# Differential attention: the eight score blocks of a head in one TensorE visit, and all masks ahead of the next head's raw queries

**Profile.** How to read it: one execution, slowest core, us unless ns; L and a number is a source line. 1 busy time by engine, 2 the same in 40 slices (tenths; PEclk the granted TensorE clock), 3 DMA queues, 4 the chain that set the end, 5 groups by cost and what they waited for, 6 DMA issues and landing times.

```text
span 2215.6 us, 32419 instructions
## 1 busy us (share of the span) xinstructions
PE 2203.4 (99%) x13130; PEld 1910.7 (86%) x13130; DVE 1624.1 (73%) x2428; ACT 1141.1 (52%) x1843; POOL 0.2 (0%) x4
## 2 busy tenths in 40 slices
PE   9999999999999999999999999999999999999999
PEld 7777899999778999998899888998987767898997
DVE  5755978787676969697777796776764777786774
ACT  5755644444475634355534563543555886543542
POOL 0000000000000000000000000000000000000000
PEclk9999999999999999999999999999999999999999
DMA  4222223232322223232311222222232112232222
GB/s 153 79 86 77 95 96 110 90 115 70 108 94 83 96 96 104 97 115 67 130 66 59 79 106 101 96 99 106 78 126 76 58 58 76 96 112 98 96 92 99
DMA packets 37300, 206.94 MB, mean 93 GB/s; under 512 B 4256, under 2 KB 4768, under 8 KB 17824
## 3 DMA queue, kind: packets, MB, share of 16 engines
q1 hardware_dynamic: 34560, 199.17, 25.6%
q10 hardware_dynamic: 2592, 5.70, 0.8%
HBM read 202.76 MB, written 2.10 MB: 92 GB/s over the span
## 4 chain that ended last, share of the span: by engine, by line
PE 93%; DVE 4%; ACT 2%; issue 1%; DMA 0%; ACTq 0%; DVEq 0%
PE ps L985 30%; PE ps L346 18%; PE ps L348 18%; PE ps L347 18%; PE ps L1508 2%; PE ps L2708 1%; PE ps L1563 1%; PE ps L1532 1%; DVE low_w L422 1%; PE ps L2239 1%; PE ps L1558 1%; ACT high_w L401 1%; PE ps L2727 1%; PE ps L1524 1%; PE ps L1214 1%
## 5 line engine op out<-in xcount | busy, mean ns | idle before, releaser
L422 DVE TENSOR_TENSOR low_w<-raw_w,high_w 128x2048 fp32r<-128x2048 f32 (+4 forms) x211 | 420.2, 1993 | 101.5 <-ACT high_w L401 101.3
L401 ACT ACTIVATE high_w<-raw_w 128x2048 fp32r<-128x2048 f32 (+4 forms) x211 | 352.1, 1670 | 147.7 <-DMA raw_w<-in_w_m_dn 93.8
L346 PE MATMUL ps<-ffn_hidh,high_w 128*128 128x512 f32 x864 | 336.6, 390 | 0.1
L347 PE MATMUL ps<-ffn_hidl,high_w 128*128 128x512 f32 x864 | 336.3, 389 | 0.0
L348 PE MATMUL ps<-ffn_hidh,low_w 128*128 128x512 f32 x864 | 336.1, 389 | 0.0
L985 PE MATMUL ps<-forms_th,forms_s 128*128 128x256 f32 x816 | 231.0, 283 | 1.9 <-ACT forms_kept L1031 1.9
L985 PE MATMUL ps<-xh,high_w 128*128 128x256 f32 x816 | 230.9, 283 | 0.0
L985 PE MATMUL ps<-xl,high_w 128*128 128x256 f32 x816 | 230.9, 283 | 0.0
L985 PE MATMUL ps<-xh,low_w 128*128 128x256 f32 x816 | 230.9, 283 | 0.0
L985 PE MATMUL ps<-forms_th,form_lows_s 128*128 128x256 f32 x816 | 230.9, 283 | 0.0
L985 PE MATMUL ps<-form_lows_t,forms_s 128*128 128x256 f32 x816 | 230.9, 283 | 0.0
(11 more groups left out here) (348 smaller groups left out, 4552.2 us busy)
## 6 DMA issues: line engine op xcount, KB each, us to landing
raw_w<-in_w_f_gu SPq DMA_DIRECT2D x44, 1024.0 KB, 4.8
raw_w<-in_w_m_up SPq DMA_DIRECT2D x32, 1024.0 KB, 4.8
raw_w<-in_w_m_dn SPq DMA_DIRECT2D x24, 1024.0 KB, 4.8
raw_w<-in_w_f_dn SPq DMA_DIRECT2D x8, 1024.0 KB, 4.8
raw_w<-in_w_m_dn SPq DMA_DIRECT2D x16, 512.0 KB, 3.4
raw_w<-in_w_b_qk SPq DMA_DIRECT2D x8, 1024.0 KB, 4.8
raw_w<-in_w_f_dn SPq DMA_DIRECT2D x8, 896.0 KB, 4.6
raw_w<-in_w_f_dn SPq DMA_DIRECT2D x16, 448.0 KB, 3.2
```

The source lines that it names most:

```text
L346: pe.matmul(out, sh, mh, start=start, stop=False)
L347: pe.matmul(out, sh, ml, start=False, stop=False)
L401: act.activation(wh[slot][:, 0:elems], raw[slot][:, 0:elems], ACT.Copy).then_inc(w_rounded, 1)
L422: dve.tensor_tensor(wl[slot][:, 0:elems], raw[slot][:, 0:elems], wh[slot][:, 0:elems].bitcast(F32), ALU.subtract).then_inc(w_split, 1)
```

**Starting point.**

| | before |
|---|---|
| time, median of 3 runs | 2218.23 us (2218.13 to 2219.28) |
| span of the profiled execution, by which all its times below go | 2215.6 us |
| TensorE matmuls busy | 2203.4 us (99%) |
| VectorE busy | 1624.1 us (73%) |
| ScalarE busy | 1141.1 us (52%) |
| granted TensorE clock, mean | 1.000 |
| chain that ended last | PE 93%, DVE 4%, ACT 2%, issue 1% |

**Task.**

```python
def diff_mixer(xn, k, v, w_q, q_gain, lam_params, head_gain, w_out, lambda_init):
    q = rms_norm((xn @ w_q).reshape(B, S, DIFF_HEADS, 2, DIFF_DH), q_gain) * (DIFF_DH ** -0.5)
    lam = ...
    def attend(args):                      # a block of 128 queries
        q_blk, bi = args
        s = jnp.einsum('bhcqd,bhckd->bhcqk', q_blk, k).astype(jnp.float32)
        s = jnp.where(kpos[None, :] <= qpos[:, None], s, -jnp.inf)
        p = jax.nn.softmax(s, axis=-1)
        a = p[:, :, 0] - lam * p[:, :, 1]
        return jnp.einsum('bhqk,bhkv->bhqv', a.astype(v.dtype), v)
    o = lax.map(attend, (qb, jnp.arange(nq)))
    o = rms_norm(o, head_gain) * (1.0 - lambda_init)
    return o.reshape(B, S, DIFF_HEADS * DIFF_VD) @ w_out
```

**Modification.** The blocks get other places. Blocks 0 and 2 share bank 5, blocks 1 and 3 bank 6, block 4 stands in bank 1, where the raw keys are made, and 5, 6 and 7 in banks 2, 3 and 4; so all eight have a place at once. TensorE makes them in one visit, then takes the column sums for the output norm of head p-2, and then ends the next head's query projection. VectorE masks all eight blocks before the raw queries, and takes `head_scale` before `square_low`; the first two masks wait until the third and fourth block stand. ScalarE takes the exponentials of query blocks 0 to 2, the root of the output norm, the exponentials of block 3, then the square of the next head's raw queries, then all four copies of turned probabilities. The raw keys wait until the block in their bank is masked.

```diff
--- before.py
+++ after.py
@@ -2590,7 +2590,12 @@
     H = sems("hn", "high low squared summed logged rooted scaled rounded split")
     NHD = 8
     FQ, FK = (f_q0, f_q1), (f_k0, f_k1)
-    F_BANK = (2, 3, 4, 5, 6, 2, 3, 4)
+    KEY_BANK = 1
+    F_PLACE = ((5, 0), (6, 0), (5, P), (6, P), (KEY_BANK, 0), (2, 0), (3, 0), (4, 0))
+
+    def diff_block(n):
+        bank, at = F_PLACE[n]
+        return ps[:, bank, at:at + (n // 2 + 1) * P]
 
     def f_probs(buf, i):
         return f_p[:, buf, CAUSAL_AT[i]:CAUSAL_AT[i + 1]]
@@ -2671,6 +2676,8 @@
                 pe.wait_ge(F["raw_staged"], 1 + which)
             elif first == 0:
                 wait_past(pe, F["logged"], 2 * p - 1 + which)
+            if first == 0 and p and which == KEY_BANK:
+                pe.wait_ge(F["masked"], 8 * (p - 1) + 5)
             x = (xh, xl) if which else (f_kh, f_kl)
             for k in range(first, end):
                 last = mm3(pe, ps[:, which, :], w_h[:, k, which * P:(which + 1) * P],
@@ -2693,19 +2700,18 @@
                 last = pe.matmul(ps[:, bank, :], blockones_r[:, :], sqr[:, which, :], start=False, stop=True)
             last.then_inc(F["sums_made"], 1)
 
-        def scores(p, st, rows_of):
-
-            if rows_of[0] == 0:
-                pe.wait_ge(F["q_staged"], p + 1)
-                pe.wait_ge(F["k_staged"], p + 1)
-                if p == 0:
-                    pe.wait_ge(F["v_staged"], 8)
-            for i in rows_of:
+        def scores(p, st):
+
+            pe.wait_ge(F["q_staged"], p + 1)
+            pe.wait_ge(F["k_staged"], p + 1)
+            if p == 0:
+                pe.wait_ge(F["v_staged"], 8)
+            wait_past(pe, F["masked"], 8 * p)
+            wait_past(pe, F["pt_copied"], TB * (p - 1))
+            for i in range(TB):
                 for hh in range(2):
-                    n = 2 * i + hh
-                    wait_past(pe, F["masked"], 8 * p + n - 4 if n > 4 else 8 * (p - 1) + min(n + 6, 8))
                     rows = slice(64 * hh, 64 * hh + 64)
-                    pe.matmul(ps[:, F_BANK[n], 0:(i + 1) * P], FQ[st][rows, i * P:(i + 1) * P],
+                    pe.matmul(diff_block(2 * i + hh), FQ[st][rows, i * P:(i + 1) * P],
                               FK[st][rows, 0:(i + 1) * P], start=True, stop=True).then_inc(F["scored"], 1)
 
         def turn_p(p, st, blocks):
@@ -2713,7 +2719,7 @@
                 u = TB * p + i
                 pe.wait_ge(F["normed"], u + 1)
                 wait_past(pe, F["pt_copied"], u - 1)
-                pe.wait_ge(F["masked"], clip(8 * (p + 1) + 5, 8 * NHD))
+                pe.wait_ge(F["masked"], clip(8 * (p + 1) + 4, 8 * NHD))
                 for j in range(i + 1):
                     last = pe.transpose(ps[:, T_BANK + i % 2, j * P:(j + 1) * P],
                                         f_probs(st, i)[:, j * P:(j + 1) * P], ident[:, :])
@@ -2737,6 +2743,8 @@
                 wait_for(pe, r_bout.ready, k + 1)
                 if k == 0:
                     pe.wait_ge(F["logged"], 2 * NHD - 1 + j)
+                    if j == KEY_BANK:
+                        pe.wait_ge(F["masked"], 8 * (NHD - 1) + 5)
                 mm3(pe, ps[:, j, :], w_h[:, k, j * P:(j + 1) * P], w_l[:, k, j * P:(j + 1) * P],
                     f_kh[:, k, :], f_kl[:, k, :], k == 0, False)
 
@@ -2755,14 +2763,13 @@
             else:
                 sums(p, 1)
                 out_first((0, 0), (0, 1), (0, 2))
-            scores(p, st, (0, 1))
+            scores(p, st)
+            if past_two(p):
+                head_sum(p - 2)
             if nx:
                 made(nx[0], 0, 6, KD)
             else:
                 out_first((1, 0), (1, 1), (1, 2))
-            if past_two(p):
-                head_sum(p - 2)
-            scores(p, st, (2, 3))
             if prev:
                 turn_p(*prev, (0, 1))
             if nx:
@@ -2886,18 +2893,16 @@
                 round_weights(act, st_diff.base + p + 2)
             else:
                 place_values(prev[0])
-            exps(p, st, (0, 1))
+            exps(p, st, (0, 1, 2))
+            if past_two(p):
+                head_root(p - 2)
+            if not nx:
+                rounded(4)
+            exps(p, st, (3,))
             if nx:
                 square(nx[0], 0)
-            else:
-                rounded(4)
-            if past_two(p):
-                head_root(p - 2)
-            exps(p, st, (2,))
             if prev:
                 copy_pt(prev[0], (0, 1))
-            exps(p, st, (3,))
-            if prev:
                 copy_pt(prev[0], (2, 3))
             if prev and nx:
                 place_values(prev[0])
@@ -2985,11 +2990,11 @@
             for i, hh in [(i, hh) for i in rows_of for hh in range(2)]:
                 n = 2 * i + hh
                 row = 4 * hh + i
-                dve.wait_ge(F["scored"], 8 * p + n + 1)
+                dve.wait_ge(F["scored"], 8 * p + n + (3 if i == 0 else 1))
                 if hh == 0:
                     wait_past(dve, F["turned"], TB * (p - 2) + i + 1)
                 stand_alone(dve.tensor_tensor_reduce(
-                    f_probs(2 if hh else st, i), ps[:, F_BANK[n], 0:(i + 1) * P],
+                    f_probs(2 if hh else st, i), diff_block(n),
                     f_causal[:, TOK - (i + 1) * P:TOK], -0.125, 3e38, ALU.add, ALU.min,
                     nmax[:, row:row + 1])).then_inc(F["masked"], 1)
 
@@ -3026,16 +3031,15 @@
         def step(p, st, nx, prev):
             if past_two(p):
                 head_low(p - 2)
-            mask(p, st, (0, 1))
+            mask(p, st, range(TB))
             if nx:
                 raw(nx[0], 0)
+            if past_two(p):
+                head_scale(p - 2)
+            if nx:
+                square_low(nx[0], 0)
             else:
                 split(3, 4)
-            mask(p, st, (2, 3))
-            if nx:
-                square_low(nx[0], 0)
-            if past_two(p):
-                head_scale(p - 2)
             if nx:
                 split_weights(dve, st_diff.base + p + 2)
             norm(p, st)
```

**Forecast.** TensorE was taken to bound the stage. Five heads at 1.35 us gave +6.7 us, the first two about +0.5, the last a gain of 0.3; the forecast was 2225 us, range 2217.5 to 2230.5.

**Outcome.**

| | before | after |
|---|---|---|
| time, median of 5 runs | 2218.44 us (2218.13 to 2219.28) | 2227.33 us (2226.71 to 2227.60) |
| span of the profiled execution | 2215.6 us | 2225.8 us |
| TensorE matmuls busy | 2203.4 us (99%) | 2202.1 us (99%) |
| granted TensorE clock, mean | 1.000 | 1.000 |

The account below looks back on a forecast made before the run.

Parts of the forecast that it names:

- The mechanism: ScalarE squares the next head's raw queries after all eight exponentials and the head root, so TensorE waits 1.35 us net a head.
- the first two heads: Heads with no root to take; forecast to come to about +0.5 us.
- the last head: Head with no next head, so no square to wait for; forecast to gain 0.3 us.
- the five between them: Heads with a root to take; forecast to lose 1.35 us net each, +6.7 us in all.
- The low part of the square: VectorE's part of the next head's squared raw queries; forecast to start near 8.2 us after the scores, 2.0 us later.
- ScalarE's own stretch: First exponential to end of the last, with square and root, less departing copies and idle time; forecast 6.92 us.
- 0.1 us for the signal: Allowance of about 0.1 us for the signal, added to TensorE's wait beyond the 0.76 us spare.
- The single visit: TensorE's merged score visit; forecast to save 0.2 to 0.5 us a head, swallowed by the wait for the square.
- The strongest way to the other side: ScalarE gets the square out before TensorE asks; only saved visits show, kernel about 2215 us; no separate chance given.
- The rival reading: From the experiments: late raw queries set the time; moving the square would leave 2226 to 2228 us; no chance given.

**Why the prediction was right.**

The prediction was 2225 us, 2217.5 to 2230.5, slower with a chance of 0.72; the change took the kernel from 2218.44 to 2227.33 us. The main cause of the loss is ScalarE's order: it squares the next head's raw queries after all eight exponentials and the root of the output norm. VectorE takes the low part of that square only then, and TensorE, which sums both parts, waits for it 1.71 us in a typical head and 10.7 us in all. With the square moved ahead of the last two exponentials, and nothing else touched, the kernel took 2220.66 us, so that 6.7 of the 8.9 us hang on that one place in the list. The mechanism was as forecast. The total came out 2.3 us above 2225, since three terms were put too low: by the traces the first two heads by 1.2 us, the last head by 1.1 and the five between them by 0.5 in all.

Point by point:

- **The low part of the square would start about 8.2 us after the scores instead of 6.21.** It started at 8.38 us. ScalarE's own stretch (eight exponentials, root and square, less the copies and the idle time that leave) was put at 6.92 us and took 1777.52 - 1770.60 = 6.92. The 0.2 us lie in its start: the first exponential began 1.46 us after the scores, where 1.03 and an estimate of 0.25 had been added. The 0.31 us of idle time in this sum stand in no row that the prediction shows; they are the square's wait for the raw queries at 1748.19 in the trace before.
- **Five heads with a root to take would lose 1.35 us each, 6.7 in all.** The sum was the later start, less 0.76 us that the low part had to spare before (from its end to TensorE's load for the sums), and 0.1 us for the signal, for which no row was shown; in the trace after it is 1778.36 - 1778.22 = 0.14. They lost 1.41 to 1.50 each, 7.2 in all.
- **The single visit would save 0.2 to 0.5 us a head, and the wait would swallow it.** With the whole change, the last matmul ahead of the sums starts at 1776.26; at its pace of 0.23 us the sums would have come 7.35 us after the scores, against 7.89 before (1752.87 - 1744.98): about 0.5 us earlier. They began 9.22 us after the scores. So TensorE did come earlier, and nothing of it reaches the end.
- **The first two heads would come to about +0.5 us together.** This term was mis-sized, and the prediction shows no working for it: they lost 1.04 and 0.67. Without an output norm to take, ScalarE's list is shorter after the change, but the low part also came earlier before it: 5.65 us after the scores in head 1 (1713.06 - 1707.41), against 7.06 after it (1715.96 - 1708.90). That is 1.41 us later with 0.76 us to spare (low part done at 1713.75, load for the sums at 1714.51), which gives 0.65; 0.67 was measured. In head 0 it came 1.40 us later with 0.41 to spare, which gives 0.99; 1.04 was measured.
- **The last head would gain 0.3 us.** It lost 0.80. This step failed: only the saved visit was counted. The change also moved the two splits of earlier heads' outputs from between the masks to behind them and behind the output scale, and the output projection needs the first of them: TensorE waited 1.7 us for it, once, where the kernel before has one such wait of 0.5 us. With the square moved the last head still took 18.47 us, so its loss is not ScalarE's square. That the split is all of it was not tried.
- **The strongest way to the other side was a square that is out before TensorE asks for it.** With the square one place earlier TensorE's wait fell to 0.31 us and the kernel to 2220.66 us, still 0.1% above before and not the 2215 us named. The condition was nearly met, and the saving was still not seen: the low part then starts 6.98 us after the scores, still 0.77 us later than the 6.21 us of before, and a head takes 19.38 us against 19.09, with 0.50 us of idle time before the second transposes that was not there. Whether a list that has the square out sooner would show the saving was not tried.

These are the rows behind the 7.89 us and head 1's spare time, in the trace before:

```profile
1713.06 0.69 DVE L2966 TENSOR_TENSOR parts_sq<-squares_sq,diff_high 128x512 fp32r<-128x512 f32 x1
...
1714.51 0.19 PEld L2692 LDWEIGHTS ps<-diff_high,blockones_r 128*128 128x128 f32 x1
...
1752.87 0.39 PE L2692 MATMUL ps<-diff_high,blockones_r 128*128 128x512 f32 x1
```

And head 1 after the change:

```profile
1715.96 0.69 DVE L2971 TENSOR_TENSOR parts_sq<-squares_sq,diff_high 128x512 fp32r<-128x512 f32 x1 [2.05 <-ACT diff_high L2828]
```

The rival reading, that the raw queries come too late because all masks go first, is refuted by three runs. With the square moved, the raw queries came as late as with the whole change (4.45 us after the scores) and 6.7 us were back. With the raw queries put back between the masks they came no sooner, 4.45 us again: what makes them late is the query projection, which the single visit has put later, and not the masks. The kernel then took 2253.73 us, since the masks of the last four blocks wait for that projection too. And with ScalarE's new list alone, in the kernel before, they came as early as ever (2.48 us after the scores), and the kernel took 2242.70 us. Nor is the visit a gain by itself: with the old lists on VectorE and ScalarE it took 2226.96 us, TensorE waiting 9.6 us in all, 1.02 in most heads, for the mask of the block in the keys' bank. So the parts don't add up. The single visit needs VectorE's masks first; most of the loss is that ScalarE's list went further than they asked for, past a result that TensorE needs within the same head. No order that was tried is faster than the kernel before.

TensorE's busy share is 99% in both profiles, and its busy time is even 1.3 us less in the slower kernel. The Trainium skill, "Trainium Kernel Development and Optimization", section "Performance Expectations", calls matmul busy time a bad metric for how close a kernel is to its roofline, since matmuls are pipelined. No run here shows a distance to the roofline, but the rounded share was no guide here either: 99% on both sides of a loss of 8.9 us. The span less the busy time does show it (12.2 us before, 23.7 after), and the waits and the chain say where it lies.

**What to carry to other kernels.**

Where one engine sets the end in a software pipeline, follow each of its inputs back to the queue that makes it, and read off the spare time: here 0.76 us lay between the end of the square's low part and TensorE's load for the sums, and a low part 2.17 us later cost 1.45 us a head. Merging two visits brought TensorE to the next sums about 0.5 us earlier here, but it moves the work that stood between them to behind the merged one. An engine with much idle time (ScalarE is busy 52%) still costs time if a short operation that the bottleneck waits for stands behind long ones that nobody waits for yet.

**What the runs showed of the hardware that was not expected.**

Some of TensorE's waits cost more than their own length. After waits of 1.71 us in the changed kernel the granted clock stayed at 1.00 (2.4 GHz; in the row: window in us, its length, busy us and count of the five engines, granted clock, DMA share, GB/s):

```profile
1778.30:1781.00 2.70, 2.64 (x15) 2.31 (x16) 2.67 (x5) 1.57 (x4) 0.00 (x0) 1.00 0.01 3
```

With the raw queries put back between the masks, TensorE was idle for 1.02 us and, after some 3 us of matmuls, for 2.89 us; the clock then read 0.50 (1.2 GHz) in the next 2.6 us. Seven transposes took 1.70 us instead of 0.93 us, and a head 24.50 us, where the low part's start and the 12.15 us that a head took from there with the whole change give 23.0. In another head of that kernel the clock fell before a wait of 2.92 us was over (0.66 in its last 0.9 us), and the head took 25.82 us. With ScalarE's new list alone TensorE waited 2.58 us; the clock read 1.00 for the first 0.8 us of its work and then 0.50, and the head took 23.55 us where the same sum gives 21.95. So the clock fell during a wait, at its end or when work had begun again, and by these sums it cost about 1.5 us or more a head on top of the wait. The Trainium skill, "TensorE: Matmul & The Clock Gate", says in "Part 1: The HAM clock gate" that the full clock is what activity releases and that half rate is the state of an idle engine. The two runs agree in so far as the half rate came with TensorE's waits, 0.50 after that of 2.89 us. The mean clock over these spans, 0.995 and 0.997, hides it.
